# Turned rows, taps and copies moved in the order of a two-layer streaming encoder step

## The chip, the cores and the metric

The kernel runs on one core of a Trainium2 chip as one program. The metric is the device time of that core in microseconds (us). The engines are called PE (TensorE, matrix products and turns), PEld (its weight loads), DVE (VectorE), ACT (ScalarE), POOL (GpSimd) and SP (SyncE, which issues most transfers). PSUM is the memory that PE writes; SBUF is the memory that all read.

## The reference, cut to what matters

Two layers run over 512 prompt rows (four tiles of 128) and 128 sample rows (8 streams of 16 rows, the fifth tile). A layer is

```
z = rmsnorm(h) @ w_in                       # c_q, c_kv, k_r, g_a, u_val, u_gate, g_c
attention: q, latent keys, softmax, values  # prompt: block-causal; samples: 256 cached rows + 16 new
y_a = rmsnorm(o_a * silu(g_a))
u = u_val * sigmoid(u_gate)
v = conv(u, 31 taps, per channel) + bias    # 30 past rows ahead of each stream
y_c = rmsnorm(silu(layernorm(v)) * silu(g_c))
h = h + [y_a, y_c] @ w_out
h = h + sigmoid(rmsnorm(h) @ w_pg) * (p @ w_pe)
```

All numbers are float32. The large products split each operand into a high and a low part and take three products (high x high, high x low, low x high).

## The kernel before, in words

Each engine has its own instruction list, written out by hand in order; semaphores join them. Large products are made in "quanta": for tile `t` and a slice `c` of 256 rows of a weight block, six matmuls of 512 columns (L692, L698, L701) into the PSUM bank `acc[t]`. Each slice of weights is split before use: ACT writes the high part (`high(i)`, WHI), then DVE the low part (`low(i)`, WLO, L1551). Part `first_i + 12` is the first slice of block `ga`.

Small results share three PSUM banks, S, T and O. `shared_bank_plan` writes down the order of the uses of each bank, and a use may begin only when the one ahead of it in that bank has been drained. In S stand the scores of each attention step, `("s", n)`, which DVE drains in `mask(n)` (L1678, into SB and NBIAS), and some keys and value rows `("k", h)`, `("v", j)`. In O stand the sample outputs `("o", s)` and the turned rows of u, `("u", c, part)`. The plan already has `("u", 2, 0)` ahead of `("o", 0)`, and the change does not touch it.

A layer runs: block `u0`, `zA`, `u1`; the first slice of `ga`; 8 sample steps `s` of attention; 32 units `u` of prompt attention (`h, i = divmod(u, 4)`, head and row block); the embeddings; `oa0`, `oa1`, `oc0`, `oc1`, `pg0`, `pg1`. Quanta of `ga` and `gc` (`filler`) fill PE's time between the attention steps. In unit `u` PE makes the scores of unit u+1, filler, the values of unit u-1, and turns the probabilities of unit u (`flip_probs`). DVE masks the scores of unit u+1, does a low part if one falls there, convolution taps, and gates. ACT makes a high part if one falls there, `probs(u+1)`, and copies turned probabilities to PT (`probs_out(u)`).

The convolution runs on DVE, one tap at a time: 30 instructions of 128x640 (`taps`, L1621) for each of four channel tiles `c`, 120 a layer. `TAP` says how many stand in which place; `TAP[s]` for the 8 sample steps and `TAP[NB + u]` for the units. Each tap waits for the one ahead of it of the same channel tile. The rows of u of a channel tile are turned by PE (`turn_u`), copied by ACT to UX (`turned_u_out`: for `c` of 2 and part 0 two copies of the past rows and three of the new ones), and the first tap is ACT's (`first_tap`). UX has two places, so channel tile 2 takes the place of 0. When all taps are done, PE turns the sums back (`turn_conv`, units 29 to 31, by `CONV_OUT`), ACT copies them to VT, and DVE takes statistics (`conv_stats`, L1762), after which come `sample_heads_out` (L1748), `norm_of_conv`, `head_out(7)` (L1743), the products for y, the normalisation and, in `low_half`, the low parts of the turned y (XLO, L1563) that block `oa0` needs.

`cache_out(s)` (ACT) copies the turned cache rows of a sample step to CTK; `sample_scores(s)` (PE, L888 and L889) needs them. `sample_values(s)` (PE, L874) writes `("o", s)`.

Of the kernel before, what the change touches and what calls it, by code (L numbers as in the profile page):

```python
# [43 lines left out]
BLK = {(l, name): l * len(BLOCKS) + i for l in range(DEPTH) for i, name in enumerate(BLOCKS)}  # L44
# [50 lines left out]
def _take(n):  # L95
    out = _left[:n]
    del _left[:n]
    return out


TAP = {place: _take(n) for place, n in zip(("z5", "z6", "z7", "z8", "z9", "l10", "l11", "q0", "q1", "g13"), (0, 4, 5, 5, 5, 6, 5, 2, 1, 8))}
for _n in range(NB):
    TAP[_n] = _take((4, 4, 3, 3, 5, 4, 4, 4)[_n])
TAP["turn"] = _take(2)

for _u, _m in enumerate((1, 1, 1, 3, 1, 1, 3, 2, 1, 1, 2, 3, 1, 1, 3, 2, 1, 1, 2, 3, 1, 1, 2, 2, 2, 1, 1, 2)):
    TAP[NB + _u] = _take(_m)
assert not _left

CONV_OUT = {UNITS - 3: (0, 1), UNITS - 2: (2, 3), UNITS - 1: (4,)}  # L110
# [72 lines left out]
def build(nc, a):  # L183
    ctx = ExitStack()
    plan = shared_bank_plan()
    with ctx:
# [19 lines left out]
        VT = sb("VT", [P, 4 * TOK])  # L206
# [73 lines left out]
        acc = [ctx.enter_context(nc.psum_tensor(f"acc{t}", [P, 512], F32)) for t in range(TILES)]  # L280
# [20 lines left out]
        acc_filled = [sem(f"acc_filled{t}") for t in range(TILES)]  # L301
        acc_drained = [sem(f"acc_drained{t}") for t in range(TILES)]
# [72 lines left out]
        def copied_wait(eng, name):  # L375

            b, i = plan[name]
            eng.wait_ge(drained[b], i + 1)
# [232 lines left out]
        def tensor_layer(pe, l):  # L611
# [236 lines left out]
            def flip_cache(s):  # L848
                name = ("c", s)
                fill_wait(pe, (l, name))  # L850
                slot = s % CACHED
                pe.wait_ge(cache_in[slot], 48 * (s // CACHED + 1 + l * NB // CACHED))
                for j in range(2):
                    flip(quad(name)[:, j, :], CKV[:, slot, j, :])

                fill_inc(flip(quad(name)[:, 2, :], CKR[:, slot, :]), (l, name))
# [105 lines left out]
            for t in range(TILES):  # L962
                quantum("ga", 0, t)
                if t == 1:
                    latent_queries(0)
                    latent_queries(1)
                if t == 2:
                    flip_cache(0)
            copied_wait(pe, (l, "ql1"))
            sample_scores(0)  # L970
            flip_cache(1)
            filler(0, slice(0, 2))
            for s in range(NB):
                if s < NB - 1:
                    sample_scores(s + 1)
                if s:
                    filler(s, slice(0, 1))
                if s == NB - 1:

                    value_rows(0)  # L980
                if s:
                    sample_values(s - 1)
                if s < NB - 2:
                    flip_cache(s + 2)
                if s == NB - 1:
                    keys(0)
                    filler(s, slice(1, 2))
                    queries(0)
                    value_rows(1)
                    filler(s, slice(2, None))  # L990
                else:
                    if s in (2, 3):
                        filler(s, slice(1, 2))
                        rotated_queries(s - 2)
                    filler(s, slice(2 if s in (0, 2, 3) else 1, None))
                if s in (0, 1):
                    turn_u(2, (s,))
                pe.wait_ge(exped, EXPS * l + s + 1)
                flip_probs(s, KEYS)
# [97 lines left out]
        def scalar_layer(act, l, th, n_sq):  # L1097
# [12 lines left out]
            def copy(out, in_, scale=None):  # L1110
                return av(out, in_, ACT.Copy) if scale is None else av(out, in_, ACT.Copy, scale=scale)  # L1111
# [118 lines left out]
            def turned_u_out(c, parts=(0, 1)):  # L1230
                ux = UX[:, c % 2]
                n = BLOCKS_16 - NB
                if c > 1:

                    act.wait_ge(conv_done, CONVS * l + TAP_AT[c - 2, TAPS - 1] + 1)
                for part in parts:
                    name = ("u", c, part)
                    if c > 1 and part == 0:
                        for g in range(2):
                            copy(ux[:, n + 4 * g:n + 4 * g + 4, 0:STATE],  # L1240
                                 VTv[:, 2 + g, c, 0:120].rearrange("p (b j) -> p b j", j=STATE))
                    filled_wait(act, (l, name))
                    if part == 0:

                        src = bank((l, name))[:, :].rearrange("p (n j) -> p n j", j=NS)
                        copy(ux[:, 0:n, STATE:], src)
                        copy(ux[:, 1:n, STATE - NS:STATE], src[:, 0:n - 1, :])
                        out = copy(ux[:, 2:n, 0:STATE - NS], src[:, 0:n - 2, 2 * NS - STATE:])
                    else:
                        out = copy(ux[:, n:, STATE:], quad(name)[:, 0, :].rearrange("p (b j) -> p b j", j=NS))  # L1250
                    drain_inc(out, (l, name))
# [83 lines left out]
            def probs_out(n, k):  # L1335
                name = ("p", n)
                filled_wait(act, (l, name))
                drain_inc(copy(PT[:, n % 2, 0:k, :], quad(name)[:, 0:k, :]), (l, name))

            def cache_out(s):  # L1340
                name = ("c", s)
                filled_wait(act, (l, name))
                at = NS * s
                copy(CTK[:, 0, at:at + PAST], bank((l, name))[:, 0:PAST])
                for j in range(2):
                    out = copy(CTK[NOPE:P, 1, at + P * j:at + P * (j + 1)], quad(name)[NOPE * j:NOPE * (j + 1), 2, :])
                drain_inc(out, (l, name))
# [28 lines left out]
                drain_inc(copy(V[:, j, :], bank((l, name))[:, :]), (l, name))  # L1376

            cache_out(0)
            cache_out(1)
            for s in range(NB):  # L1380
                probs(s, KEYS)
                if s:
                    sample_out(s - 1)
                if s < NB - 2:
                    cache_out(s + 2)
                if s == NB - 1:
                    value_rows_out(0)
                    keys_out(0)
                    value_rows_out(1)
                if s in (0, NB - 3, NB - 2):  # L1390

                    split_high(s)
                    probs_out(s, 3)
                    block_out(s)
                    if s == 0:
                        turned_u_out(2, (s,))
                else:
                    split_high(s)
                    block_out(s)
                    if s == 1:  # L1400
                        turned_u_out(2, (s,))
                    probs_out(s, 3)
                    if s == 1:
                        first_tap(2)
# [18 lines left out]
            for u in range(UNITS):  # L1423
                h, i = divmod(u, 4)
                split_high(NB + u)
                if u < UNITS - 1:
                    probs(NB + u + 1, P * ((i + 1) % 4 + 1))
                for t in CONV_OUT.get(u, ()):
                    act.wait_ge(acc_filled[t], BLK[l, "cv"] + 1)
                    copy(VT[:, 512 * t:512 * (t + 1)], acc[t][:, :]).then_inc(acc_drained[t], 1)  # L1430
                if u == 2:
                    value_rows_out(3)
                if i == 2 and h in (1, 3, 5):
                    queries_out(h + 1)
                if i == 3 and h in (0, 2, 4):

                    keys_out(h + 2)
                if u:
                    probs_out(NB + u, i + 1)
                if u == 1:  # L1440
                    first_tap(3)
                block_out(NB + u)
# [85 lines left out]
        def vector_layer(dve, l, chain, halves, k_th):  # L1528
# [127 lines left out]
            taps("l11")  # L1656
            for g in range(2):
                taps(f"q{g}")
                name = f"qs{g}"
                filled_wait(dve, (l, name))  # L1660

                heads = QS.rearrange("p s (g x) t -> p x g s t", x=2)
                rope = ROPET.rearrange("p a (s t) -> p a s t", t=NS).unsqueeze(2).to_broadcast([P, 2, 2, NB, NS])
                new = bank((l, name))[:, :].rearrange("p (g x s t) -> p x g s t", x=2, s=NB, t=NS)
                at = slice(2 * g, 2 * g + 2)
                nc.vector.tensor_copy(heads[0:NOPE, 0, at], new[NOPE:P, 0])
                tt(heads[NOPE:P, 0, at], new[0:NOPE, 0], rope[0:NOPE, 1], ALU.mult)
                drain_inc(tt(heads[:, 1, at], new[:, 1], rope[:, 0], ALU.mult), (l, name))

            low(first_i + 12)  # L1670
            gated_u(1)
            taps("g13")

# [435 lines left out]
```

## Time and profile before

| | us |
|---|---|
| median of 3 runs | 772.76 (772.35 to 772.8) |
| the profiled execution | 773.0 |
| its span, from the first to the last instruction | 770.8 |
| PE busy | 751.6 |
| DVE busy | 561.9 |
| ACT busy | 429.2 |

The difference of 2.2 us between the profiled execution and its span lies around the instructions. PE's busy time counts an instruction to its modelled end, so matmuls that overlap count once.

### The profile page before, as it was taken

What the parts mean: (1) busy time and instruction counts of PE and PEld (TensorE: products, weight loads), DVE (VectorE), ACT (ScalarE), POOL (GpSimd) and SP (SyncE); (2) the same over time, 40 slices, a digit from 0 to 9 for tenths busy, and PEclk for the clock granted to TensorE, in tenths of its full rate; (3) what the DMA queues carried; (4) which work ended last, traced back from release to release, by engine and by line L of the source; (5) the groups of instructions that cost most, each with busy time, mean ns of one, the idle gap of its engine ahead of it and who ended that gap; (6) DMA issues with size and microseconds to landing.
All of it is one profiled execution on the core that took longest, in us unless ns stands there. A gap on an engine that the chain in (4) does not pass through costs nothing.

```text
span 770.8 us, 10602 instructions
## 1 busy us (share of the span) xinstructions
PE 751.6 (98%) x3749; PEld 602.4 (78%) x3749; DVE 561.9 (73%) x1084; ACT 429.2 (56%) x1002; POOL 91.3 (12%) x161
## 2 busy tenths in 40 slices
PE   9999999999999999999999999999999999999995
PEld 7899887767777588888888988777777766888874
DVE  3459988978887976546463798878888789656477
ACT  3865655675556733263366585547655668223564
POOL 1500323420000500000000030353000000000000
PEclk9999999999999999999999999999999999999998
DMA  8742223411000353412283323233111014331203
GB/s 273 224 125 82 87 72 86 114 36 37 19 28 28 103 184 126 136 55 82 67 275 85 96 73 80 73 82 81 42 37 40 1 34 172 100 132 62 94 10 136
DMA packets 50680, 70.67 MB, mean 92 GB/s; under 512 B 15582, under 2 KB 28154, under 8 KB 50614
## 3 DMA queue, kind: packets, MB, share of 16 engines
q1 hardware_dynamic: 44746, 59.27, 24.9%
q0 software_dynamic: 5824, 10.73, 5.0%
q8 instruction: 30, 0.49, 0.3%
q14 instruction: 20, 0.16, 0.1%
q10 hardware_dynamic: 60, 0.02, 0.0%
HBM read 60.79 MB, written 9.27 MB: 91 GB/s over the span
## 4 chain that ended last, share of the span: by engine, by line
PE 83%; DVE 9%; ACT 6%; issue 1%; POOL 0%; ACTq 0%; POOLq 0%
PE acc L692 18%; PE acc L701 18%; PE acc L698 18%; PE acc L836 4%; PE sharedT L616 4%; PE sharedS L927 3%; PE sharedO L941 3%; PE sharedO L616 2%; PE sharedS L616 2%; DVE VT L1621 2%; DVE WLO L1551 1%; ACT WHI L1111 1%; PE sharedT L902 1%; PE sharedO L874 1%; DVE SB L1678 1%
## 5 line engine op out<-in xcount | busy, mean ns | idle before, releaser
L692 PE MATMUL acc<-WHI,XHI 128*128 128x512 f32 (+1 forms) x710 | 305.1, 430 | 0.6 <-DVE WLO L1551 0.3
L701 PE MATMUL acc<-WHI,XLO 128*128 128x512 f32 (+1 forms) x710 | 274.7, 387 | 0.0
L698 PE MATMUL acc<-WLO,XHI 128*128 128x512 f32 (+1 forms) x710 | 274.5, 387 | 0.0
L1621 DVE SCALAR_TENSOR_TENSOR VT<-UX,CWT,VT 128x640 f32<-128x640 f32 x240 | 211.3, 882 | 4.6
L692 PEld LDWEIGHTS acc<-WHI,XHI 128*128 128x128 f32 x710 | 133.7, 188 | 30.5 <-issue 6.8
L698 PEld LDWEIGHTS acc<-WLO,XHI 128*128 128x128 f32 x710 | 133.9, 189 | 27.4 <-issue 6.2
L1551 DVE SCALAR_TENSOR_TENSOR WLO<-WR,GT,WHI 128x512 fp32r<-128x512 f32 (+1 forms) x142 | 98.6, 736 | 77.2 <-ACT WHI L1111 76.4
L701 PEld LDWEIGHTS acc<-WHI,XLO 128*128 128x128 f32 x710 | 133.3, 188 | 26.2
L1111 ACT ACTIVATE WHI<-WR,GT 128x512 fp32r<-128x512 f32 (+1 forms) x142 | 93.4, 708 | 90.0 <-PE acc L701 89.8
L1332 ACT ACTIVATE SB<-SB,NBIAS 128x128 f32<-128x128 f32 (+2 forms) x80 | 44.5, 556 | 43.4 <-DVE NBIAS L1678 43.0
L1678 DVE CUSTOM_DVE_ANT_0 SB<-sharedS,MASK 128x128 f32<-128x128 f32 (+2 forms) x80 | 38.3, 478 | 26.2 <-PE sharedS L927 21.3
L1111 ACT ACTIVATE PT<-sharedT 128x384 f32<-128x384 f32 (+1 forms) x80 | 35.7, 447 | 33.4 <-PE sharedT L616 32.6
L941 PEld LDWEIGHTS sharedO<-V,PT 128*128 128x128 f32 x320 | 45.1, 191 | 8.7 <-issue 3.8
L927 PE MATMUL sharedS<-KH,QH 128*128 128x128 f32 (+3 forms) x128 | 46.3, 443 | 1.8 <-DVE NBIAS L1678 1.8
L941 PE MATMUL sharedO<-V,PT 128*128 128x128 f32 x320 | 46.2, 275 | 0.2
L1107 ACT ACTIVATE SB<-H 128x512 bf16<-128x512 f32 (+1 forms) x50 | 39.9, 798 | 7.7 <-DVE H L1893 4.6
L1973 POOL DMA_DIRECT2D ZN<-Z x16 | 7.8, 493 | 239.1 <-DVE Z L1651 239.1
L836 PE MATMUL acc<-WR,PTR 128*128 128x512 f32 x80 | 36.0, 592 | 0.0
L616 PE MATMUL sharedT<-IDENT,SB 128*128 128x128 f32 x208 | 35.8, 273 | 0.0
L1207 ACT ACTIVATE TH<-acc,HR 128x512 f32<-128x512 f32 x40 | 27.4, 689 | 9.4 <-PE acc L701 7.6
L1844 DVE SCALAR_TENSOR_TENSOR H<-acc,RS,H 128x512 f32<-128x512 f32 x40 | 28.4, 745 | 3.9 <-PE acc L701 2.9
L1111 ACT ACTIVATE XHI<-sharedO 128x512 fp32r<-128x512 f32 x22 | 13.1, 597 | 27.6 <-PE sharedO L616 27.6
(213 smaller groups left out, 886.5 us busy)
## 6 DMA issues: line engine op xcount, KB each, us to landing
WR<-in_w_in_dram SPq DMA_DIRECT2D x32, 256.0 KB, 3.0
WR<-in_w_in_dram SPq DMA_DIRECT2D x16, 512.0 KB, 3.6
WR<-in_w_out_dram SPq DMA_DIRECT2D x16, 512.0 KB, 3.6
WR<-in_w_pg_dram SPq DMA_DIRECT2D x16, 512.0 KB, 3.5
H<-in_x_prompt_dram SPq DMA_DIRECT2D x16, 256.0 KB, 4.4
WR<-in_w_in_dram SPq DMA_DIRECT2D x8, 416.0 KB, 5.8
residual_spill<-H SPq DMA_DIRECT2D x5, 512.0 KB, 3.4
H<-residual_spill SPq DMA_DIRECT2D x10, 256.0 KB, 3.4
```

The lines of the kernel that those rows point to most:

```text
L616: return nc.tensor.transpose(out, in_, IDENT[0:rows, 0:rows])
L692: mm(out, hi, w_hi, start=(first and k == 0), stop=False)
L698: mm(out, hi, w_lo, start=False, stop=False)
L701: last = mm(out, lo, w_hi, start=False, stop=(final and k == 1))
L836: last = mm(acc[t][:, :], PTR[:, k, P * t:P * (t + 1)], WR[:, j % RAW, k, :], start=(k == 0), stop=(k == 1))
L927: fill_inc(mm(bank((l, name))[:, 0:w], QH[:, h % 3, P * i:P * (i + 1)], KH[:, h % 3, 0:w], start=True, stop=True), (l, name))
L941: last = mm(quad(name)[:, i, :], PT[:, n % 2, j, :], V[:, j, P * (h // 2):P * (h // 2 + 1)], start=(j == 0), stop=(j == i))
L1111: return av(out, in_, ACT.Copy) if scale is None else av(out, in_, ACT.Copy, scale=scale)
L1332: av(SB[:, n % 2, 0:w], SB[:, n % 2, 0:w], ACT.Exp, scale=-1.0, bias=NBIAS[:, n:n + 1], accum_out=SUMS[:, n:n + 1]).then_inc(exped, 1)
L1551: out = stt(out=split_place(i, 1, k, n), in0=raw_rows(i, raw, k), scalar=gain_column(i, k), in1=split_place(i, 0, k, n).bitcast(F32), op0= ...
L1621: stt(out=out, in0=src, scalar=w, in1=out, op0=ALU.mult, op1=ALU.add).then_inc(conv_done, 1)
L1678: drain_inc(nc.vector.tensor_tensor_reduce(SB[:, n % 2, 0:w], bank((l, name))[:, 0:w], add, -SCALE, 3e38, ALU.add, ALU.min, NBIAS[:, n:n + ...
```

## The change

It moves work in the order of four engines' lists and changes no arithmetic. Per layer:

1. PE turns the prompt rows of channel tile 2 (`turn_u(2, (0,))`) after the first slice of `ga` and ahead of the first sample scores, where it stood behind the filler of sample step 0. ACT's five copies for it (`turned_u_out(2, (0,))`) stand between `cache_out(0)` and `cache_out(1)`, where they stood at the end of sample step 0.
2. Taps are redistributed: sample steps 3 and 5 take one more each. Units 1, 6, 9, 14, 17, 22 and 23 take one more. Unit 2 goes from 1 to 0, units 10 and 18 from 2 to 0, units 11 and 19 from 3 to 2, unit 24 from 2 to 1, unit 25 from 1 to 0. The sum stays 120.
3. DVE's low part of `first_i + 12` stands ahead of its wait for the second group of sample queries, where it stood behind the three instructions on that group.
4. ACT's copies of the convolution's turned sums stand behind `probs_out(u)` in units 29 to 31, where they stood ahead of it.

```diff
-    TAP[_n] = _take((4, 4, 3, 3, 5, 4, 4, 4)[_n])
+    TAP[_n] = _take((4, 4, 3, 4, 5, 5, 4, 4)[_n])
...
-for _u, _m in enumerate((1, 1, 1, 3, 1, 1, 3, 2, 1, 1, 2, 3, 1, 1, 3, 2, 1, 1, 2, 3, 1, 1, 2, 2, 2, 1, 1, 2)):
+for _u, _m in enumerate((1, 2, 0, 3, 1, 1, 4, 2, 1, 2, 0, 2, 1, 1, 4, 2, 1, 2, 0, 2, 1, 1, 3, 3, 1, 0, 1, 2)):
     TAP[NB + _u] = _take(_m)
...
                     flip_cache(0)
+            turn_u(2, (0,))
             copied_wait(pe, (l, "ql1"))
             sample_scores(0)
...
-                if s in (0, 1):
+                if s == 1:
                     turn_u(2, (s,))
...
             cache_out(0)
+            turned_u_out(2, (0,))
             cache_out(1)
...
                     block_out(s)
-                    if s == 0:
-                        turned_u_out(2, (s,))
...
                     probs(NB + u + 1, P * ((i + 1) % 4 + 1))
-                for t in CONV_OUT.get(u, ()):
-                    act.wait_ge(acc_filled[t], BLK[l, "cv"] + 1)
-                    copy(VT[:, 512 * t:512 * (t + 1)], acc[t][:, :]).then_inc(acc_drained[t], 1)
...
                     probs_out(NB + u, i + 1)
+                for t in CONV_OUT.get(u, ()):
+                    act.wait_ge(acc_filled[t], BLK[l, "cv"] + 1)
+                    copy(VT[:, 512 * t:512 * (t + 1)], acc[t][:, :]).then_inc(acc_drained[t], 1)
...
                 taps(f"q{g}")
+                if g == 1:
+
+                    low(first_i + 12)
                 name = f"qs{g}"
...
-            low(first_i + 12)
             gated_u(1)
```

## Rows read from the trace of the kernel before

**Rows 1.** The page's first part: busy us, share, instructions of each engine

```profile
PE 751.6 (98%) x3749; PEld 602.4 (78%) x3749; DVE 561.9 (73%) x1084; ACT 429.2 (56%) x1002; POOL 91.3 (12%) x161
```

**Rows 2.** Waits of PE: total us, times, longest us

```profile
PE sharedS L896 <- DVE NBIAS L1678: 4.5, 4, 1.2
PE sharedO L874 <- ACT UX L1111: 1.8, 2, 0.9
PE sharedS L927 <- DVE NBIAS L1678: 1.8, 2, 0.9
```

**Rows 3.** Waits of DVE, columns as above

```profile
DVE SB L1678 <- PE sharedS L927: 21.3, 36, 1.7
...
DVE SB L1678 <- PE sharedS L889: 4.6, 6, 1.3
...
DVE H L1598 <- ACT TH L1207: 3.5, 10, 0.5
```

**Rows 4.** Timeline of PE, samples of layer 0: start, us, instruction [idle before]

```profile
99.83 0.47 PE L692 MATMUL acc<-WHI,XHI 128*128 128x512 f32 x1 [0.17 <-issue]
...
108.97 0.62 PE L888 MATMUL sharedS<-CTK,V 128*128 128x272 f32 x2
...
114.25 0.60 PE L616 MATMUL sharedO<-IDENT,H 128*128 128x128 f32 x4
...
116.16 0.39 PE L698 MATMUL acc<-WLO,XHI 128*128 128x512 f32 x1
116.39 0.40 PE L701 MATMUL acc<-WHI,XLO 128*128 128x512 f32 x1
117.69 0.71 PE L874 MATMUL sharedO<-PT,V 128*128 128x128 f32 x4 [0.90 <-ACT UX L1111]
```

**Rows 5.** Timeline of ACT, samples of layer 0

```profile
110.42 0.95 ACT L1111 ACTIVATE CTK<-sharedT 128x256 f32<-128x256 f32 x3 [3.08 <-PE sharedT L616]
...
116.16 1.48 ACT L1111 ACTIVATE UX<-sharedO 128x512 f32<-128x512 f32 x3
```

**Rows 6.** Timeline of PE, units of layer 0

```profile
166.68 1.12 PE L950 MATMUL sharedS<-WKV,CKVT 128*128 128x512 f32 x2
...
170.04 1.13 PE L896 MATMUL sharedS<-CKVT,WKV 128*128 128x512 f32 x2
...
192.12 1.13 PE L896 MATMUL sharedS<-CKVT,WKV 128*128 128x512 f32 x2 [1.07 <-DVE NBIAS L1678]
...
214.29 1.13 PE L896 MATMUL sharedS<-CKVT,WKV 128*128 128x512 f32 x2 [1.19 <-DVE NBIAS L1678]
...
232.24 1.12 PE L927 MATMUL sharedS<-KH,QH 128*128 128x512 f32 x2 [0.89 <-DVE NBIAS L1678]
```

**Rows 7.** Timeline of DVE, units of layer 0

```profile
165.92 0.69 DVE L1678 CUSTOM_DVE_ANT_0 SB<-sharedS,MASK 128x512 f32<-128x512 f32 x1 [0.64 <-PE sharedS L927]
...
188.85 1.42 DVE L1551 SCALAR_TENSOR_TENSOR WLO<-WR,GT,WHI 128x512 fp32r<-128x512 f32 x2
190.18 1.68 DVE L1621 SCALAR_TENSOR_TENSOR VT<-UX,CWT,VT 128x640 f32<-128x640 f32 x2
191.78 0.28 DVE L1678 CUSTOM_DVE_ANT_0 SB<-sharedS,MASK 128x128 f32<-128x128 f32 x1
```

**Rows 8.** Timeline of ACT, last unit of layer 0

```profile
246.23 0.61 ACT L1111 ACTIVATE VT<-acc 128x512 f32<-128x512 f32 x1
247.81 0.60 ACT L1111 ACTIVATE PT<-sharedT 128x512 f32<-128x512 f32 x1 [0.97 <-PE sharedT L616]
```

**Rows 9.** Timeline of DVE, behind the last unit of layer 0

```profile
247.48 0.19 DVE L1748 RECIPROCAL SSUM<-SSUM 128x8 f32<-128x8 f32 x1
...
250.49 0.42 DVE L1743 TENSOR_TENSOR OTOK<-sharedO,RSUM 128x256 f32<-128x256 f32 x1 [0.32 <-PE sharedO L941]
...
271.44 0.68 DVE L1563 TENSOR_TENSOR XLO<-sharedS,XHI 128x512 fp32r<-128x512 f32 x1
```

**Rows 10.** Timeline of PE, block oa0 of layer 0, tile 4

```profile
273.39 0.39 PE L692 MATMUL acc<-WHI,XHI 128*128 128x512 f32 x1
```

## The prediction, on record before the result

> **What bounds the kernel now.** I read the page first: PE is busy for 751.6 of 770.8 us, so it stands still for 19.2 us, and DVE for far more [rows 1]. No order of instructions takes PE's own work away, so a change of order can win what is in those 19.2 us, and nothing else. Next come the waits of PE: three kinds add up to 8.1 us, all inside attention, and each comes a few times with nearly the same length [rows 2]. The reader is to see there who is late: twice ACT's copies to UX, four times and twice DVE's masks. Then I read the timelines of PE, DVE and ACT around each wait in layer 0; layer 1 repeats them, which the counts say.
>
> The idle time in a row runs from the modelled end of the matmul ahead. The true loss is the distance of the starts less the usual distance. In front of the stalled sample values the last two matmuls start 0.23 apart, and the next starts 1.30 behind: the loss is 1.07, where the mark says 0.90 [rows 4]. So I add 0.17 to each mark.
>
> **Turned rows of u earlier (edit 1).** `("u", 2, 0)` stands ahead of `("o", 0)` in bank O. ACT drains it with five copies; the three from PSUM run from 116.16 for 1.48 us [rows 5], until 117.64, and PE's sample values start at 117.69 [rows 4]. The wait is this drain. With the edit the four turns (0.60 long) move from 114.25 to just ahead of the scores at 108.97; PE does the same work, so the move itself is worth 0. ACT then ends the copies near 109.0 + 0.6 + 1.5, that is about 110.8 if PE arrives 0.3 earlier (edit 3). Behind them in ACT's queue stands `cache_out(1)`, at 110.42 now [rows 5]: it slips by 0.4 to 110.8 and ends near 111.75. PE wants it for its second scores, which the four turns put later too, so 0.1 is left. The values then find their bank drained 5 us before. Gain per layer: 1.07 - 0.1, about 1.0. Bounds: 1.07 if the slip is hidden, 0.7 if all 0.4 of it reaches PE. No DMA is moved, and no queue of SP or POOL is passed.
>
> **Low part 12 earlier (edit 3).** PE starts the first slice of `ga` at 99.83 after a mark of 0.17 [rows 4], that is 0.33 late, for this low part. Three DVE instructions on sample queries come off its path; they themselves wait for PE first, so the low part fills DVE's idle time. Only one such mark is in the trace, so I count it once: 0.3. Bounds 0 and 0.33 in each layer. Edits 1 and 3 together: 2 x 1.0 + 0.3 = 2.3.
>
> **Taps (edit 2).** The wait in front of 192.12 runs like this. DVE ends a low part at 190.27, does two taps (1.68), then the mask of 0.28 at 191.78 [rows 7]. PE's keys share bank S with these scores and start as the mask ends [rows 6]. With no tap in that unit the mask follows the low part, ends near 190.6, and PE, which would be ready at 192.12 - 1.24 = 190.88, does not wait. The tap that went to the unit ahead (9) lies in front of a mask that waits for PE: 36 such marks make 21.3 us, 0.59 each [rows 3]. A tap costs 0.80 to 0.88, so it sticks out by 0.3, and the mask behind it is 0.3 later. PE's only use of that mask at once is its next scores, which carry no mark now, so I cost this at 0 (bound: 0.3). The same holds at 214.29. Gain per layer: (1.07 + 0.17) + (1.19 + 0.17) = 2.6; the four waits of this kind add up to the same, 4.5 + 4 x 0.17 = 5.2 in two layers [rows 2].
>
> In unit 1 the added tap stands in front of the mask at 165.92, which now idles 0.64 for PE [rows 7]. The tap pushes it by 0.2, and here PE is close behind: its value rows at 166.68 start as that mask ends (165.92 + 0.69) [rows 6]. Loss 0.2 per layer; bounds 0 and 0.3. The tap that leaves unit 2 wins nothing, since PE's keys at 170.04 carry no idle mark [rows 6].
>
> Units 22 to 25 aim at the scores at 232.24 (0.89 + 0.17 = 1.06) [rows 6]. But unit 24's lost tap has only gone to unit 23: between the mask of unit 23 and the one that PE waits for there are 2 + 2 taps before and 3 + 1 after. The late mask stays late, and the one ahead of it is 0.8 to 0.9 later, which makes PE wait sooner for a part of the same time. I take a loss of 0.1 per layer. Bounds: a gain of 1.06 if that mask does come earlier, a loss of 0.5 if the two waits do not overlap.
>
> The added taps of sample steps 3 and 5 and of units 6, 14 and 22 I cost at nothing: behind them DVE idles for scores (4.6 us in 6 marks among the samples, 0.59 each in the units) or for ACT's gates (3.5 us in 10) [rows 3]. Without that cover each would cost up to 0.88.
>
> **Convolution's copies later (edit 4).** In unit 31 ACT copies the last tile at 246.23 and then waits for PE until `probs_out` at 247.81 [rows 8]. With the order turned the copy starts about 0.5 behind 247.81, near 248.3, 2.0 later. Queued behind it on DVE are the last statistics and then everything from 247.48 on [rows 9]. DVE has one mark of 0.32 at 250.49 that absorbs a part, so its work is 1.7 later from there. I found no further mark up to the low part of y's tile 4 at 271.44, which ends at 272.12 [rows 9]; PE wants it at 273.39 [rows 10]. That slack is 1.27, or 1.0 if the hand-over takes some 0.2. So PE stands for 1.7 - 1.0 = 0.7 at `oa0`. Bounds: 0 if DVE finds slack that I do not see, 1.7 if none is there at all. `probs_out(30)` comes some tenths earlier, but the statistics of unit 29 push the mask of unit 30 as much: 0. Loss per layer 0.7.
>
> **The sum.** Against the profiled execution's 773.0: - 2.3 (edits 1, 3) - 5.2 (keys) + 0.4 (value rows) + 0.2 (unit 24) + 1.4 (copies) = - 5.5, so 767.5. That execution is 0.2 above the median of the runs, so I predict 767.3.
>
> **A rule against it.** The keys' wait comes back with the same length in bank S [rows 6]. The Trainium skill, "Perfetto Trace Analysis", section Optimization Strategy, says that consistent bubbles can mean that there is not enough PSUM for the next tile. By that rule the bank has to be doubled and the taps do not matter: the sum would be - 0.3. The row at 170.04 speaks against it: same bank, same order of uses, one tap in place of two, and no wait.
>
> **The rivals.** (a) The copies cost nothing, because DVE's delay is absorbed before `oa0`: 773.0 - 6.9, as a run 765.9. The 1.27 of slack speaks against it, the many parts of DVE's chain for it. (b) As (a), and the scores at 232.24 come early too: 2 x (1.06 + 0.1) less, 763.5. For it: that unit lost two taps; against it: the count of taps above. (c) The keys' wait is the bank's and stays: 773.0 - 0.3, as a run 772.5. (d) Slower: DVE becomes the bound, since the cover of the added taps in units 1, 6, 9, 14, 17, 22 and 23 is not there once PE comes earlier. All other terms win 3.05 per layer (5.5 + 0.4 + 0.2, halved), so it decides once those seven taps cost PE more than 0.44 each; at 0.88 each they cost 6.2 and the run takes 772.8 + 2 x 3.1 = 779. Against it: DVE is idle for 27% of the span [rows 1], and 0.59 stands in front of such masks.
>
> **Chances.** A kernel of this length tells a difference from none at about 0.2%, 1.5 us. My forecast 0.55, (a) 0.2, (b) 0.1, (c) 0.09, (d) 0.06. Faster: the first three, 0.85; within 0.2%: (c), 0.09; slower: (d), 0.06. The range reaches from (b) at 763.5 to 770.0, where the copies cost their upper bound of 1.7 in each layer (+ 2.0) and a few tenths more are lost at units 1 and 24. The forecast's own range is 766.0 to 769.5.
>
> **What would show it.** In the profile after: no wait of PE L874 for UX; none of L896 for NBIAS, or below 0.3; one of L950 in unit 2 of some tenths more; the scores of unit 25 or 26 still late by about 1 us in sum; a wait of PE at `oa0` for XLO of 0.3 to 0.9, with the statistics of tile 4 some 2 us later against PE. I am wrong if waits for NBIAS keep their 6.3 us in sum, if PE waits at new scores behind units 9, 17 or 23 by a whole tap, or if the wait at `oa0` is over 1.7.

## The result

| | us | ratio to before |
|---|---|---|
| before, median of 4 runs | 772.64 (772.35 to 772.8) | |
| after, median of 4 runs | 766.82 (766.59 to 768.8) | 0.9928, 95% interval 0.9913 to 0.9943 |
| after, the profiled execution's span | 764.8 (before 770.8) | |

The kernel is faster by 5.8 us, where 5.5 was forecast (767.3). The time alone does not tell the forecast from rival (a), at 765.9; the waits in the trace and the first two experiments do.

### The profile page after: what moved, and what is told of

Read it like the earlier page. It is cut to its first block, busy times and chain, and to the rows that moved or that the text cites. A ratio compares the mean times of both kernels' runs of the same rounds, so it can differ in the third digit from the quotient of the medians.

```text
span 764.8 us, 10602 instructions
## 1 busy us (share of the span) xinstructions
PE 750.2 (98%) x3749; PEld 601.6 (79%) x3749; DVE 561.6 (73%) x1084; ACT 429.0 (56%) x1002; POOL 91.3 (12%) x161
## 4 chain that ended last, share of the span: by engine, by line
PE 84%; DVE 11%; ACT 2%; issue 2%; DMA 1%; SPq 0%; ACTq 0%
PE acc L692 19%; PE acc L701 19%; PE acc L698 19%; PE sharedT L616 5%; PE sharedS L927 4%; PE sharedO L941 4%; PE sharedO L616 2%; PE sharedS L616 2%; PE sharedT L902 1%; DVE VT L1621 1%; DVE WLO L1551 1%; PE sharedS L888 1%; DVE VT L1760 1%; PE sharedO L874 1%; PE sharedS L889 1%
## 5 line engine op out<-in xcount | busy, mean ns | idle before, releaser
L927 PE MATMUL sharedS<-KH,QH 128*128 128x128 f32 (+3 forms) x128 | 46.5, 445 | 1.5 <-DVE NBIAS L1680 1.5
L616 PE MATMUL sharedT<-IDENT,SB 128*128 128x128 f32 x208 | 35.8, 272 | 0.0
```

What stands on the lines that cost most here:

```text
L616: return nc.tensor.transpose(out, in_, IDENT[0:rows, 0:rows])
L927: fill_inc(mm(bank((l, name))[:, 0:w], QH[:, h % 3, P * i:P * (i + 1)], KH[:, h % 3, 0:w], start=True, stop=True), (l, name))
```

## The profile after

The page's busy times of after:

```profile
PE 750.2 (98%) x3749; PEld 601.6 (79%) x3749; DVE 561.6 (73%) x1084; ACT 429.0 (56%) x1002; POOL 91.3 (12%) x161
```

Span less PE's busy time was 19.2 us [rows 1] and is 764.8 - 750.2 = 14.6 now. The work of each engine is what it was. What changed is seen in the waits of PE of after (total us, times, longest us):

```profile
PE sharedS L927 <- DVE NBIAS L1680: 1.5, 4, 0.4
PE sharedO L616 <- DVE XLO L1563: 1.2, 2, 0.7
PE acc L726 <- POOL TH L1947: 1.1, 1, 1.1
PE sharedS L950 <- DVE NBIAS L1680: 0.6, 2, 0.3
```

Of the three kinds in [rows 2], two are gone: L874 for UX and L896 for NBIAS. L927 has gone from 2 x 0.9 to 4 x 0.4. Two are new: the value rows of unit 2 (L950) and turned rows of y (L616), which come behind attention.

**Samples of layer 0**, timeline of PE after (start, us, instruction, idle before):

```profile
108.53 0.60 PE L616 MATMUL sharedO<-IDENT,H 128*128 128x128 f32 x4
108.97 0.62 PE L888 MATMUL sharedS<-CTK,V 128*128 128x272 f32 x2
...
116.08 0.40 PE L701 MATMUL acc<-WHI,XLO 128*128 128x512 f32 x1
116.31 0.60 PE L874 MATMUL sharedO<-PT,V 128*128 128x128 f32 x4
```

and of ACT after:

```profile
109.17 1.50 ACT L1112 ACTIVATE UX<-sharedO 128x512 f32<-128x512 f32 x3 [1.72 <-PE sharedO L616]
110.53 0.98 ACT L1112 ACTIVATE CTK<-sharedT 128x256 f32<-128x256 f32 x3
```

The four turns stand ahead of the scores, ACT drains them by 110.67, and the sample values follow the product ahead by 0.23, with no wait, where it was 1.30 in [rows 4]. Two things cancel at the scores: they come 0.4 earlier for the low part, 0.4 later for the turns, and start at 108.97 as before. `cache_out(1)` slips by 0.11 only [rows 5].

**Unit 10**, timeline of DVE after, then of PE:

```profile
187.65 1.41 DVE L1551 SCALAR_TENSOR_TENSOR WLO<-WR,GT,WHI 128x512 fp32r<-128x512 f32 x2
189.19 0.29 DVE L1680 CUSTOM_DVE_ANT_0 SB<-sharedS,MASK 128x128 f32<-128x128 f32 x1
189.41 0.08 DVE L1680 DVE_READ_ACCUMULATOR2_ANT NBIAS<- 128x1 f32 x1
```

```profile
189.46 0.40 PE L701 MATMUL acc<-WHI,XLO 128*128 128x512 f32 x1
189.69 1.02 PE L896 MATMUL sharedS<-CKVT,WKV 128*128 128x512 f32 x2
```

The mask follows the low part, where two taps stood between them [rows 7], and the keys follow the product ahead by 0.23, where they stood 1.07 behind its modelled end [rows 6].

**The end of attention**, timeline of ACT after, then of DVE, then of PE:

```profile
243.89 0.60 ACT L1112 ACTIVATE PT<-sharedT 128x512 f32<-128x512 f32 x1 [1.05 <-PE sharedT L616]
244.38 0.59 ACT L1112 ACTIVATE VT<-acc 128x512 f32<-128x512 f32 x1
```

```profile
245.61 0.18 DVE L1750 RECIPROCAL SSUM<-SSUM 128x8 f32<-128x8 f32 x1
...
248.50 0.42 DVE L1745 TENSOR_TENSOR OTOK<-sharedO,RSUM 128x256 f32<-128x256 f32 x1
...
263.08 0.68 DVE L1563 TENSOR_TENSOR XLO<-sharedO,XHI 128x512 fp32r<-128x512 f32 x1
```

```profile
261.35 1.88 PE L836 MATMUL acc<-WR,PTR 128*128 128x512 f32 x4
263.91 0.63 PE L616 MATMUL sharedO<-IDENT,H 128*128 128x128 f32 x4 [0.68 <-DVE XLO L1563]
```

The rows of before that these are held against, PE, then DVE, then PE again:

```profile
246.40 0.94 PE L941 MATMUL sharedO<-V,PT 128*128 128x128 f32 x6
```

```profile
265.07 0.68 DVE L1563 TENSOR_TENSOR XLO<-sharedO,XHI 128x512 fp32r<-128x512 f32 x1
```

```profile
266.99 0.60 PE L616 MATMUL sharedO<-IDENT,H 128*128 128x128 f32 x4
```

and PE after, at the same instruction as the first:

```profile
242.53 0.89 PE L941 MATMUL sharedO<-V,PT 128*128 128x128 f32 x6
```

PE enters this stretch 3.87 earlier than before (its values of unit 31 start at 242.53, before at 246.40), so each row of before less 3.87 is where it would stand without a delay. The copy would be at 242.36 [rows 8] and stands at 244.38: 2.02 late. SSUM is 2.00 late, and OTOK 1.88 [rows 9]. The low part of y's tile 0, which frees bank O, is still 1.88 late (before, it starts at 265.07), ends at 263.76, and PE's turn of the next tile in that bank starts 0.15 behind that.

## Experiments

The first four split the change. Each ran beside the kernel before on one chip: 772.94 us, median of 13 runs.

**All but the copies.** After, with edit 4 undone:

```diff
                     probs(NB + u + 1, P * ((i + 1) % 4 + 1))
+                for t in CONV_OUT.get(u, ()):
+                    act.wait_ge(acc_filled[t], BLK[l, "cv"] + 1)
+                    copy(VT[:, 512 * t:512 * (t + 1)], acc[t][:, :]).then_inc(acc_drained[t], 1)
...
                     probs_out(NB + u, i + 1)
-                for t in CONV_OUT.get(u, ()):
```

> The changed kernel with ACT's convolution copies back ahead of probs_out (edits 1 to 3 without edit 4). My theory: the late copies delay DVE by 1.7 us and PE waits 0.68 and 0.5 us (marks) for XLO at the turns of y; without them both waits go and a small wait of 0.25 us per layer at the values of unit 30 comes back: 765.4 us, 1.4 below the changed kernel. Rival (a), the copies cost nothing and PE would wait at the y turns for DVE anyway because PE now comes earlier: 766.8, as the changed kernel. Rival (e), the late copies are a gain elsewhere: 767.5 or more.

Measured: 765.25 us, ratio 0.9897 (0.988 to 0.9913), 1.6 us below after. The wait of L616 for XLO is not among its waits. The late copies cost about what the first theory says, and rival (a) falls.

**The copies alone.** Before, with edit 4:

```diff
-                for t in CONV_OUT.get(u, ()):
...
                     probs_out(NB + u, i + 1)
+                for t in CONV_OUT.get(u, ()):
```

> The kernel before with edit 4 alone. My theory: slower by 0.5 to 0.7 us per layer, 774.0 us, with a wait of PE for XLO at the turn of y's tile 3 of about 0.6 us in each layer. Rival (a), hidden: 772.6. Rival (e), a gain of the 0.25 us per layer at the values of unit 30: 772.1.

Measured: 774.91 us, ratio 1.0021 (1.0011 to 1.003): slower by 2.0, where 0.5 to 0.7 in each layer was expected. Its waits of PE are those of [rows 2] and one more:

```profile
PE sharedO L616 <- DVE XLO L1563: 1.2, 2, 0.7
```

That is one wait in each layer, 0.7 and 0.5 by the marks. PE's starts move there by 0.84 and 0.70, and by another tenth within the next 2.5 us; together that is about the 1.7 by which the spans differ (772.5 against 770.8). So one edit of the four makes the kernel slower, on its own as among the others.

**The taps alone.** Before, with the two lists of edit 2:

```diff
-(1, 1, 1, 3, 1, 1, 3, 2, 1, 1, 2, 3, 1, 1, 3, 2, 1, 1, 2, 3, 1, 1, 2, 2, 2, 1, 1, 2)
+(1, 2, 0, 3, 1, 1, 4, 2, 1, 2, 0, 2, 1, 1, 4, 2, 1, 2, 0, 2, 1, 1, 3, 3, 1, 0, 1, 2)
```

> The kernel before with the redistributed taps alone (edit 2). My theory: the two waits of the keys per layer go (1.24 and 1.36 us each), 0.2 per layer is lost at the value rows of unit 2 and nothing is won at unit 25: 767.6 us. Rival (c), the wait is the shared bank's and not the taps': 772.6. Rival (b), the wait of the scores in unit 26 goes as well: 765.5.

Measured: 767.87 us, ratio 0.9928 (0.9913 to 0.9943): 5.1 faster. Its waits of PE for NBIAS:

```profile
PE sharedS L927 <- DVE NBIAS L1678: 1.5, 4, 0.4
...
PE sharedS L950 <- DVE NBIAS L1678: 0.6, 2, 0.3
```

The keys' waits are gone and no bank was added, so rival (c) falls. L927 keeps most of its sum, which is against rival (b).

**The turned rows and the low part.** Before, with edits 1 and 3:

```diff
+            turn_u(2, (0,))
             copied_wait(pe, (l, "ql1"))
...
+                if g == 1:
+                    low(first_i + 12)
```

> The kernel before with the turn of channel tile 2 and the low part earlier (edits 1 and 3), taps and copies as before. My theory: the wait of the sample values for UX goes in both layers (1.07 us each) and the low part gives about 0.3 once: 770.2 us. Rival: PE's time is given back at the next sample steps, because DVE and ACT do not come earlier with it: 772.0 or more.

Measured: 770.59 us, ratio 0.9962 (0.9947 to 0.9977): 2.35 faster. PE's first slice of `ga` starts 0.31 earlier, and between there and the sample values of layer 0 another 1.05 is won. The three parts add up to -5.1 - 2.35 + 2.0 = -5.4, against -5.8 for the whole.

The second four test the mechanisms, on another chip, beside the kernel before at 772.91 us, median of 7 runs.

**Three taps ahead of the keys' mask.** Before, with a tap more where the change has two fewer:

```diff
-(1, 1, 1, 3, 1, 1, 3, 2, 1, 1, 2, 3, 1, 1, 3, 2, 1, 1, 2, 3, 1, 1, 2, 2, 2, 1, 1, 2)
+(1, 1, 1, 3, 1, 1, 3, 2, 1, 1, 3, 2, 1, 1, 3, 2, 1, 1, 3, 2, 1, 1, 2, 2, 2, 1, 1, 2)
```

> The kernel before, with one tap moved from units 11 and 19 into units 10 and 18, which then hold three taps ahead of the mask on which the keys wait, in place of two. By the theory of the taps this mask comes one tap (0.80 to 0.88 us) later, and each of the four waits of PE L896 for NBIAS (4.5 us in all) grows by as much: 4 x 0.84 = 3.4, so 776.3 us beside 772.9 of the kernel before; between 775.5 and 776.6. By the rival, that the wait belongs to the bank that keys and scores share, the taps don't matter: 772.9, and the four waits stay at 4.5.

Measured: 779.04 us (776.48 to 780.31), ratio 1.0072 (1.0051 to 1.0092). The waits grew as the taps say, from 4.5 to 8.2:

```profile
PE sharedS L896 <- DVE NBIAS L1678: 8.2, 4, 2.1
```

PE's keys start 0.92 later against the instruction ahead at each of the four places, together 3.7, where 3.4 was expected. But the span grew by 6.1 (776.9). Compared start by start, the rest sits in two places. At the program's start 1.4 is lost by PE's first product with a low part (8.20 before, 9.59 here), of which 0.2 is given back at once; 0.6 of it is a wait for the transfer of H. Another 1.4 is lost in the 4 us behind one of the longer waits, where the granted clock falls. That wait, in the timeline of PE, layer 0:

```profile
217.34 1.64 PE L896 MATMUL sharedS<-CKVT,WKV 128*128 128x512 f32 x2 [2.11 <-DVE NBIAS L1678]
```

The windows of the trace there (from:to, length, then PE, PEld, DVE, ACT and POOL busy, granted clock, DMA share, GB/s):

```profile
214.50:217.30 2.80, 0.72 (x4) 0.24 (x2) 2.73 (x6) 0.33 (x1) 0.00 (x0) 1.00 0.57 177
217.30:218.50 1.20, 1.16 (x2) 0.63 (x3) 0.78 (x1) 0.49 (x2) 0.00 (x0) 0.72 0.07 24
218.50:219.00 0.50, 0.50 (x3) 0.23 (x2) 0.00 (x0) 0.00 (x0) 0.00 (x0) 0.50 0.00 0
219.00:220.00 1.00, 1.00 (x6) 1.00 (x6) 0.99 (x2) 0.74 (x2) 0.00 (x0) 0.50 0.00 0
220.00:221.00 1.00, 1.00 (x7) 1.00 (x6) 0.50 (x1) 0.01 (x1) 0.00 (x0) 0.50 0.00 0
221.00:223.00 2.00, 2.00 (x14) 1.80 (x14) 1.30 (x4) 1.20 (x3) 0.00 (x0) 0.94 0.00 0
```

The taps' theory holds for the waits, and the rival (8.2 in place of 4.5) is out. The total missed the expectation by 2.7 for reasons that it did not have. The spread of the four runs goes with the clock: their spans are 774.4, 776.9, 777.2 and 778.3 at mean granted clocks of 0.996, 0.994, 0.992 and 0.989. The run at 0.996, the clock of the kernel before, took 776.48, inside the expected range. Only the run of 776.9 was profiled, so where the others lost time is not shown.

**The last copy early.** After, with the copies late in units 29 and 30 only:

```diff
+                for t in CONV_OUT.get(u, ()) if u == UNITS - 1 else ():   # ahead of probs_out
...
-                for t in CONV_OUT.get(u, ()):                             # behind probs_out
+                for t in CONV_OUT.get(u, ()) if u < UNITS - 1 else ():
```

> The kernel after, in which the copies of the convolution's tiles in units 29 and 30 stand late, as after, and the one of the last tile in unit 31 stands early, as before. The first theory is that the price of the copies (1.6 us between the kernel after and the one without that edit) comes from the last tile alone, whose copy waits for the last probabilities: then 765.2, some tenths either way, and no wait of PE at the turned rows of y. The rival is that the late copies of units 29 and 30 delay the statistics too: then about 766 to 766.8, with a wait at the turned rows of y of 0.3 or more.

Measured: 766.15 us, ratio 0.9908 (0.9891 to 0.9924). By the time alone that is in the rival's range, 0.9 above the first theory. The trace speaks for the theory: the span is 763.1, against 763.3 without edit 4, PE's starts differ from that kernel's by 0.3 at most, and PE does not wait at the turned rows of y. The spans of the four runs, 763.1 to 763.9, lie among those without edit 4 (763.0 to 764.1) and below those of after (764.4 to 765.5). So the wait hangs on the last tile's copy. Of the 0.9 by which the medians differ, about half lies in the spans of the middle runs and the rest outside them; it stays open. The two intervals overlap, and the two kernels ran on different chips.

**The taps put again.** The kernel with all but the copies, with taps elsewhere (two in each layer; the expectation's "three" is a slip, its list is right):

```diff
-(1, 2, 0, 3, 1, 1, 4, 2, 1, 2, 0, 2, 1, 1, 4, 2, 1, 2, 0, 2, 1, 1, 3, 3, 1, 0, 1, 2)
+(1, 1, 1, 3, 1, 1, 4, 2, 1, 2, 0, 2, 1, 1, 4, 2, 1, 2, 0, 2, 1, 1, 4, 2, 1, 0, 1, 2)
```

> The kernel after without the late copies (765.25), with three taps of each layer put elsewhere: the one that the change moved from unit 2 to unit 1 goes back, and one goes from unit 23 to unit 22, so that units 22 to 25 hold 4, 2, 1, 0. By the theory the value rows no longer wait for unit 1's mask (0.2 per layer), and the mask ahead of the scores of units 25 and 26 comes a tap earlier, which takes the waits of PE L927 for NBIAS (1.5 us with the tenths that the marks leave out, about 0.9 per layer) away: 765.25 - 2 x 0.2 - 2 x 0.8 = 763.3. If those waits do not hang on unit 23's tap, 764.9. If the fourth tap in unit 22 finds no cover, as far as 766.5.

Measured: 763.47 us, ratio 0.9878 (0.9863 to 0.9893), the fastest with the next one: 9.4 below before and 3.4 below after. Its waits of PE, all that are listed:

```profile
PE sharedO L616 <- DMA H<-in_x_prompt_dram: 1.2, 1, 1.2
PE acc L726 <- POOL TH L1947: 1.1, 1, 1.1
PE acc L692 <- ACT WHI L1112: 0.5, 1, 0.5
PE acc L692 <- DVE WLO L1551: 0.3, 1, 0.3
```

No wait for a mask, a copy of u or the convolution is left. The first three stand in the first 8 us of the program. Against the kernel without edit 4, the scores of units 25 and 26 win 0.92 in each layer. The tap that mattered is seen in the timelines of DVE, first of after:

```profile
223.79 1.80 DVE L1621 SCALAR_TENSOR_TENSOR VT<-UX,CWT,VT 128x640 f32<-128x640 f32 x2
225.51 0.42 DVE L1680 CUSTOM_DVE_ANT_0 SB<-sharedS,MASK 128x256 f32<-128x256 f32 x1
```

and of this kernel:

```profile
224.11 0.88 DVE L1621 SCALAR_TENSOR_TENSOR VT<-UX,CWT,VT 128x640 f32<-128x640 f32 x1
224.90 0.42 DVE L1680 CUSTOM_DVE_ANT_0 SB<-sharedS,MASK 128x256 f32<-128x256 f32 x1
```

With one tap in place of two ahead of it the mask ends at 225.3 in place of 225.9, before PE wants it. The fourth tap of unit 22 found cover.

**Both.** The taps put again, with the copies late in units 29 and 30 (the diffs of the two kernels ahead, together).

> Both of the edits before in one kernel: the taps put again, and the copies late in units 29 and 30 but early for the last tile. If the late copies of units 29 and 30 are free, the time of the kernel with the taps put again, 763.3 by its theory, within 0.3; if they gain because the probabilities come earlier, some tenths less; if they delay the statistics, 764 or more.

Measured: 763.67 us, ratio 0.9877 (0.9863 to 0.9892): the same as without. Late copies in units 29 and 30 neither win nor cost here by more than the runs can tell.

## Why the prediction was right

The shifts of PE's starts between the two traces, before against after, give each term of the sum in both layers together:

| term | forecast | in the trace | alone on the chip |
|---|---|---|---|
| edits 1 and 3 | -2.3 | -2.5 | -2.35 |
| keys' waits | -5.2 | -5.6 | -5.1 with the next two |
| value rows, unit 2 | +0.4 | +0.4 | |
| units 24 and 25 | +0.2 | +0.2 | |
| copies | +1.4 | +1.7 | +2.0; +1.6 undone |
| sum | -5.5 | -5.8 | -5.8 the whole |

The trace's column takes each step with the tenth that the instructions just behind it add, and leaves out the drifts of a tenth between the steps; the spans differ by 6.0. The keys won 0.4 more than forecast and the copies cost 0.3 more: that these two errors nearly cancel in the sum is luck.

- **What bounds it.** PE's work is the floor, and the gain came out of its 19.2 us of standing still: 4.6 by the page's balance. The rest of the 6.0 by which the spans differ is in PE's busy time (751.6 to 750.2), which counts to the modelled ends, so that a mark is less than its loss.
- **Edit 1.** The drain was the wait. Of `cache_out(1)`'s slip little is left at PE, as forecast.
- **Edit 3.** I counted its 0.3 once, since one mark stood in the trace; PE's starts win 0.25 at the same place in layer 1 too.
- **Edit 2.** The bubbles of equal length in bank S were the taps ahead of the mask. The rule from the Trainium skill, "Perfetto Trace Analysis", section Optimization Strategy, names too little PSUM as a possible cause of consistent bubbles. That is not the cause here: with the same banks the bubbles went from 4.5 us to none without the taps and to 8.2 with one more tap each. The row at 170.04 [rows 6] had pointed that way. The marks with 0.17 added came out at the start of the keys, 5.2 in all; what the sum missed is the second matmul of each pair of keys, which stood 0.54 behind the first at 192.12 and stands 0.43 behind it now.
- **Units 22 to 25.** The scores moved as the count of taps said: one long wait became two short ones, +0.64 at the first and -0.52 at the second in layer 0, so 0.12 is lost there. The kernel with the taps put again shows that rival (b)'s gain was to be had, by moving one more tap ahead of unit 23's mask, not by this change.
- **Rival (d).** Of the seven added taps those in units 1 and 23 made short waits, 0.2 and 0.6 by the starts; the other five made none.
- **Edit 4.** The mechanism and its price held: ACT's copy 2.0 late, DVE's chain nearly as late down to y. One step was misplaced. The text has PE wait at `oa0`, for the low part of y's tile 4. PE waits earlier, at the turn of tile 3 in bank O, which the low part of tile 0 has to free first. There the trace of before has that low part's end at 265.75 and PE's turn at 266.99: 1.24 of slack, much the same as the 1.27 that I read at tile 4. So 1.88 - 1.24 and 0.15 for the hand-over make 0.8, for the 0.7 in the text. The number was right by the likeness of two slacks. Also, DVE's mark of 0.32 absorbed 0.12 only, since the hand-over in it does not go away; the 1.7 of delay was 1.88.

## What to carry to other kernels

A wait that returns with the same length is dissolved by what stands ahead of its releaser in that engine's queue: count the optional instructions there before a bank is added, and move them to where the engine idles. For a delayed chain, slack is read at every later use of each buffer that it frees, not only at the reader of its result. A change of several edits is worth splitting on the chip: here one of four cost 1.6 us, and without it, and with two taps per layer put elsewhere, the gain is 9.4 us in place of 5.8.

## What was not expected of the hardware

In the kernel with three taps the granted clock was 1.00 while PE waited 2.11 us, then fell to 0.50, the lower of the two levels (1.2 GHz), some tenths after PE had begun to work again, and stayed there until about 221. That cost 1.4 us behind a wait that had itself grown by 0.92. Behind another wait, of 1.99 us in the same layer, the granted clock stayed at 1.00. So it did in layer 1, behind a wait of 1.99 us and behind one of 2.11 us, as long as the one with the fall. The latter ends at 597.57, inside this window (columns as above):

```profile
595.00:600.00 5.00, 2.89 (x15) 1.75 (x15) 4.51 (x8) 1.48 (x6) 0.00 (x0) 1.00 0.32 105
```

The length of the wait alone therefore does not tell whether the clock falls. In the kernel before, no wait of PE inside attention is longer than 1.2 us [rows 2]. One such fall behind a wait was profiled, so what brings it about is not shown.
